# Token-major activations from transposes of hT, a nineteenth row buffer, and the last four expert rows gathered in halves

### What is the reference?

```python
def peer_ffn(h, w_q, sub_keys, expert_u, expert_v):
    ...
        q = jnp.einsum('cd,de->ce', xc, w_q).astype(jnp.float32).reshape(C, PEER_HEADS, 2, half)
        s = jnp.einsum('chpk,pnk->chpn', q, sub_keys.astype(jnp.float32))
        sv, si = lax.top_k(s, K)
        cand = sv[:, :, 0, :, None] + sv[:, :, 1, None, :]
        ...
        top_v, top_pos = lax.top_k(cand, K)
        eid = jnp.take_along_axis(cand_id, top_pos, axis=-1)
        gate = jax.nn.softmax(top_v, axis=-1)
        u = expert_u[eid]
        act = jax.nn.gelu(jnp.einsum('cd,chkd->chk', xc, u).astype(jnp.float32), approximate=False)
        vv = expert_v[eid]
        y = jnp.einsum('chk,chkd->cd', (gate * act).astype(vv.dtype), vv)
...
        h2 = rmsnorm(x, norm2_g[l]) * (1.0 + sc2) + sh2
        x = x + g2 * peer_ffn(h2, peer_wq[l], peer_subkeys[l], peer_u[l], peer_v[l])
    return rmsnorm(x, final_g)
```

### What does the change do?

The activations for the dots are made by transposing `hT` back on TensorE and copying the result out on ScalarE; the four broadcasts of scale and shift rows, the copies of them and the multiplications and additions by them on VectorE are removed. The two areas that are now adjacent give one row buffer more, of 19, which is free from the start. The first three expert sums stand ahead of the second tile's query, the queries stand behind other numbers of rows, and tile 0 of the second head's query is computed with tile 1. The last four rows are gathered as separate halves, `u` and `v`.

```diff
-EARLY = [0, 1, 2, 3, 4, 5, 6, 7, 17, 8]
-EARLY_ROWS, ROWS, ONCE = len(EARLY), 18, 17
-ROWS_BEFORE_QUERY = {1: 4, 2: 10, 3: 18, 4: 29, 5: 40, 6: 52, 7: 64}
-ROW_JOINS = {14: (9, 1), 20: (10, 2), 30: (11, 3), 42: (12, 4), 54: (13, 5), 66: (14, 6), 79: (15, 7), 80: (16, 7)}
+EARLY = [0, 1, 2, 18, 3, 4, 5, 6, 7, 17, 8]
+EARLY_ROWS, ROWS, ONCE = len(EARLY), 19, 17
+ROWS_BEFORE_QUERY = {1: 6, 2: 14, 3: 23, 4: 33, 5: 43, 6: 54, 7: 65}
+ROW_JOINS = {17: (9, 1), 26: (10, 2), 36: (11, 3), 47: (12, 4), 58: (13, 5), 70: (14, 6), 82: (15, 7), 83: (16, 7)}
...
+PARTED, V_LANDS_AS = EXPERTS_EACH - 4, 12
...
+        areaB = sb("areaB", 9728)
         areaA = sb("areaA", 8216)
-        areaB = sb("areaB", 9728)
...
+        areas_seam = nc.alloc_sbuf_tensor_at("areas_seam", [P, UNIT], F32, offset=start["areaB"] + 4 * 8192)
...
-            return B3 + t + 2 * (k // 4)
+            return (BX, 1)[k // 4]
...
+        def v_arrived(n):
+
+            m = n - V_LANDS_AS
+            return row_in[ROW_OF[m]], 16 * (USE_OF[m] + 1)
...
+            def back_transposes(t):
+
+                for k in range(KC):
+                    pe.wait_ge(hT_act, HT_LAST + KC * t + k + 1 if k % 4 else HT_LAST + KC * t + k + 4)
+                    last = nc.tensor.transpose(ps[:, last_bank(t, k), (k % 4) * P:(k % 4 + 1) * P],
+                                               hT[:, k, t * P:(t + 1) * P], c_("ident"))
+                    if k % 4 == 3:
+                        last.then_inc(h_T, 1)
...
+            def expert_sums(n0, n1):
...
+                    if n >= PARTED:
+                        pe.wait_ge(*v_arrived(n))
...
             wo2_part(1, 1).then_inc(unit_done, 1)
-            broadcast_half(3, 0)
+            transposes_of(0)
             wo2_part(3, 1).then_inc(unit_done, 1)
-            broadcast_half(3, 1)
-            transposes_of(0)
+            back_transposes(0)
             wo2_part(0, 1).then_inc(unit_done, 1)
-            broadcast_half(4, 0)
             wo2_part(2, 1).then_inc(unit_done, 1)
-            broadcast_half(4, 1)
-            pe.wait_ge(hT_act, HT_LAST + KC)
-            query_tile(1, 0)
+            expert_sums(0, 2)
+            pe.wait_ge(h_ready, 2)
             transposes_of(1)
+            expert_sums(2, 3)
             first_query(1).then_inc(unit_done, 1)
...
             first_scores(1).then_inc(s_mm, 1)
+            back_transposes(1)
...
-            done = 0
+            done = 3
             for h in range(1, HEADS):
...
-            row_copy(3, scale_row)
             hT_tile(0)
+
+            def h_copy(t):
+
+                for b in range(2):
+                    act.wait_ge(h_T, 2 * t + b + 1)
+                    A(xn[:, t, 512 * b:512 * b + 512], ps[:, last_bank(t, 4 * b), :], ACT.Identity).then_inc(h_ready, 1)
+
+            h_copy(0)
+            A(stat[:, 46:47], c_("ones", 0, 1), ACT.Exp)
...
             gate_exp(0)
+            A(stat[:, 62:63], c_("ones", 0, 1), ACT.Gelu)
+            weigh(0)
+            weigh(1)
             A(stat[:, 46:47], c_("ones", 0, 1), ACT.Sqrt)
-            row_copy(4, shift_row)
...
             A(stat[:, 46:47], c_("ones", 0, 1), ACT.Gelu)
+            weigh(2)
             hT_tile(1)
...
+            h_copy(1)
...
-            for n in range(EXPERTS_EACH):
+            for n in range(3, EXPERTS_EACH):
                 weigh(n)
...
+            halves = experts.rearrange("e (h d) -> (e h) d", h=2)
             pool.wait_ge(rows_open, 1)
-            for n in range(EXPERTS_EACH):
+            for n in range(PARTED):
...
+            def gather_u(n):
+
+                pool.wait_ge(row_used, ROW_BEFORE[n] + 1)
+                pool.indirect_dma_start(row[ROW_OF[n]][:, 0:D], None, halves,
+                                        bass.IndirectOffsetOnAxis(ap=part_idx[0][:, n - PARTED:n - PARTED + 1], axis=0))\
+                    .then_inc(row_in[ROW_OF[n]], 16)
+
+            def gather_v(n):
+
+                pool.wait_ge(row_used, n - V_LANDS_AS + 1)
+                pool.indirect_dma_start(row[ROW_OF[n]][:, D:2 * D], None, halves,
+                                        bass.IndirectOffsetOnAxis(ap=part_idx[1][:, n - PARTED:n - PARTED + 1], axis=0))\
+                    .then_inc(v_arrived(n)[0], 16)
+
+            gather_u(PARTED)
+            gather_u(PARTED + 1)
+            gather_u(PARTED + 2)
+            gather_v(PARTED)
+            gather_u(PARTED + 3)
+            gather_v(PARTED + 1)
+            gather_v(PARTED + 2)
+            gather_v(PARTED + 3)
...
-            spread(3, modT[:, 80:88])
-            spread(4, modT[:, 72:80])
...
+                if (h, t) == (HEADS - 1, 1):
+                    final = slice(NT * TOPK - 4, NT * TOPK)
+                    for n in range(2):
+                        own(V.tensor_scalar(part_f[n], pick[1][:, final], 2.0, float(n), ALU.mult, ALU.add))
...
             less_maximum(0)
-            scale(0)
+            dve.wait_ge(h_ready, 2)
+            dot_product(0)
+            normalise_gates(0)
             last_attention_residual(1, 0)
+            dot_product(1)
             last_attention_residual(1, 1)
-            shift(0)
+            dot_product(2)
             dve.wait_ge(sq_sum, 3)
             last_mean(1)
             last_norm(1)
-            dot_product(0)
-            normalise_gates(0)
-            for n in range(1, 8):
+            for n in range(3, 9):
                 dot_product(n)
...
                 if n == TOPK - 1:
-                    scale(1)
-                    shift(1)
+                    dve.wait_ge(h_ready, 4)
```

More of the change, by code:

```diff
@@ L93 @@
     USE_OF.append(ROW_OF.count(ROW_OF[_n]))
+PARTED, V_LANDS_AS = EXPERTS_EACH - 4, 12
+assert all(ROW_OF.index(ROW_OF[_n], _n) == _n and ROW_OF[_n] not in ROW_OF[_n + 1:]
+           for _n in range(PARTED - V_LANDS_AS, EXPERTS_EACH - V_LANDS_AS))
 HT_LAST = 16
@@ L154, in build @@
         spare = sb("spare", UNIT)
-        scale_row = [areaB[:, 8192:8704], areaB[:, 8704:9216]]
-        shift_row = [areaB[:, 9216:9728], areaA[:, 0:512]]
+        areas_seam = nc.alloc_sbuf_tensor_at("areas_seam", [P, UNIT], F32, offset=start["areaB"] + 4 * 8192)
+        assert start["areaA"] == start["areaB"] + 4 * 9728
         modT = sb("modT", 96)
@@ L193, in build @@
         row = ([cut(areaB, r * UNIT, UNIT) for r in range(3)] + slot + [spare[:, :]]
-               + [mT_flat[:, :], query_w[0]] + query_w[1:] + [hT_flat[:, :], diag_gate[:, :]])
+               + [mT_flat[:, :], query_w[0]] + query_w[1:] + [hT_flat[:, :], diag_gate[:, :], areas_seam[:, :]])
         def second_half(u):
@@ L272, in build @@
         pool_T = cut(areaA, 3072, 4, T)
-        diag2 = mod_sum[:, 4 * T:4 * T + D]
         score = [cut(areaA, 4096 + 512 * (h % 4), 512) for h in range(HEADS)]
@@ L293, in build @@
         idx = sb("idx", NT * SLOTS, U32)
+        part_buf, part_at = sb("part_buf", 8, U32), sb("part_at", 8)
+        part_idx, part_f = [part_buf[:, 4 * n:4 * n + 4] for n in range(2)], [part_at[:, 4 * n:4 * n + 4] for n in range(2)]
         shift_part = sb("shift_part", T)
@@ L338, in build @@
         s_mm, s_ready = sem("s_mm"), sem("s_ready")
-        wo2_first, q_first_mm, q_first, s_first_mm, s_first = (sem("wo2_first"), sem("q_first_mm"), sem("q_first"),
-                                                               sem("s_first_mm"), sem("s_first"))
+        wo2_first, first_mm = sem("wo2_first"), sem("first_mm")
+        h_T, h_ready = sem("h_T"), sem("h_ready")
         x_first, raw_T, raw_hT = sem("x_first"), sem("raw_T"), sem("raw_hT")
@@ L583, in broadcast_half @@
                     pe.wait_ge(row_ready, 2 * n + h)
-                mm(ps[:, row_bank(n, h), :], c_("ones"), (diag2 if n == 4 else diag)[:, 512 * h:512 * h + 512], start=True,
+                mm(ps[:, row_bank(n, h), :], c_("ones"), diag[:, 512 * h:512 * h + 512], start=True,
                    stop=True).then_inc(row_mm, 1)
@@ L1033, in raw_transposes @@
                 last.then_inc(raw_T, 1)
[L1035 to L1042, removed]
             def first_query(t, ks=range(KC)):
@@ L1063, in first_scores @@
                 return last
+            def expert_sums(n0, n1):
+                for n in range(n0, n1):
+                    t = n // TOPK % NT
+                    pe.wait_ge(spread_ready, n + 1)
+                    if n >= PARTED:
+                        pe.wait_ge(*v_arrived(n))
+                    first, final = n in (0, TOPK), n >= EXPERTS_EACH - 2 * TOPK and n % TOPK == TOPK - 1
+                    for b in range(2):
+                        last = mm(ps[:, B3 + 2 * b + t, :], spread_w[n // FEW % 2][:, n % FEW, :],
+                                  row[ROW_OF[n]][:, D + 512 * b:D + 512 * b + 512], start=first, stop=final)
+                        if n == EXPERTS_EACH - 1:
+                            last.then_inc(y_done, 1)
+                    if n < EXPERTS_EACH - 1:
+                        last.then_inc(row_used, 1)
             raw_transposes(0)
@@ L1067, in _ @@
```

(99 more changed lines are left out.)

### What does the profiler show before the change?

The page is one execution under the profiler, slowest core; times in us unless marked ns, Lnnn a source line. Parts: engine busy times, 40 slices in busy tenths (PEclk is TensorE's granted clock), DMA queues, the critical chain, the costliest instruction groups (busy, mean ns, idle before and its releaser), DMA issues.

```text
span 1252.2 us, 14923 instructions
## 1 busy us (share of the span) xinstructions
PE 1117.5 (89%) x4792; PEld 734.4 (59%) x4792; DVE 865.3 (69%) x1929; ACT 481.5 (38%) x1118; POOL 467.6 (37%) x356
## 2 busy tenths in 40 slices
PE   3999999999999998999999999887877968778775
PEld 3899899749999998875665555333322323223222
DVE  6585568546888888756996866858668486585555
ACT  2225152044333335533535343433433334334344
POOL 0133343013544552302434555454543535444410
PEclk9999999999999998999999999999898999999999
DMA  9656675564667865464999999999999999999994
GB/s 382 258 212 238 278 269 181 223 235 165 272 274 296 326 277 202 178 260 164 374 397 395 422 421 420 421 421 421 421 421 422 421 422 421 420 421 422 422 422 181
DMA packets 57231, 413.10 MB, mean 330 GB/s; under 512 B 6480, under 2 KB 6480, under 8 KB 7120
## 3 DMA queue, kind: packets, MB, share of 16 engines
q0 software_dynamic: 40752, 296.24, 57.6%
q1 hardware_dynamic: 16272, 115.83, 23.7%
q10 hardware_dynamic: 144, 0.26, 0.1%
HBM read 411.26 MB, written 1.05 MB: 329 GB/s over the span
## 4 chain that ended last, share of the span: by engine, by line
PE 57%; DMA 28%; DVE 8%; ACT 4%; issue 2%; SPq 0%; POOL 0%; ACTq 0%; DVEq 0%; POOLq 0%
PE ps L1117 14%; DMA areaB<-in_experts,idx 11%; PE ps L508 6%; PE ps L510 6%; PE ps L509 6%; DMA ring<-in_experts,idx 6%; DMA gate_area<-in_experts,idx 6%; PE ps L549 5%; PE ps L495 4%; DMA small<-in_experts,idx 3%; PE ps L1000 2%; PE ps L769 2%; PE ps L615 2%; DMA areaB<-in_mod_w 2%; PE ps L475 1%
## 5 line engine op out<-in xcount | busy, mean ns | idle before, releaser
L1445 ACT ACTIVATE act<-now 128x1 f32<-128x1 f32 x256 | 50.9, 199 | 263.2 <-DVE now L2257 261.5
L1117 PE MATMUL ps<-areaB,mod_sum 128*128 128x512 f32 x248 | 123.3, 634 | 27.8 <-ACT mod_sum L1452 27.7
L1537 POOL TENSOR_TENSOR w_lo<-ring,w_hi 128x512 fp32r<-128x512 f32 x41 | 98.3, 2412 | 58.3 <-ACT w_hi L1216 58.1
L1702 DVE SCALAR_TENSOR_TENSOR mod_sum<-mod_ring,cols,mod_sum 128x256 f32<-128x256 f32 x280 | 118.9, 499 | 0.0
L1593 POOL DMA_INDIRECT areaB<-in_experts,idx x62 | 67.9, 1096 | 131.6 <-PE ps L1117 66.4
L1452 ACT ACTIVATE mod_sum<-small,act 128x128 f32<-128x128 f32 x256 | 102.8, 402 | 23.2
L1117 PE MATMUL ps<-ring,mod_sum 128*128 128x512 f32 x204 | 100.0, 617 | 11.7 <-ACT mod_sum L1452 11.7
L1117 PEld LDWEIGHTS ps<-areaB,mod_sum 128*128 128x128 f32 x248 | 46.7, 199 | 101.3 <-ACT mod_sum L1452 57.5
L1713 DVE TENSOR_TENSOR w_lo<-ring,w_hi 128x1536 fp32r<-128x1536 f32 x41 | 88.1, 2173 | 25.1 <-ACT w_hi L1216 25.1
L2257 DVE CUSTOM_DVE_ANT_0 areaB<-areaB,xn 128x1024 f32<-128x1024 f32 x62 | 75.2, 1223 | 42.1 <-DMA areaB<-in_experts,idx 41.8
L1117 PE MATMUL ps<-gate_area,mod_sum 128*128 128x512 f32 x168 | 83.8, 627 | 19.2 <-ACT mod_sum L1452 19.2
(11 more groups left out here) (414 smaller groups left out, 2498.2 us busy)
## 6 DMA issues: line engine op xcount, KB each, us to landing
ring<-in_stream SPq DMA_DIRECT2D x75, 1024.0 KB, 5.9
mod_ring<-in_mod_w POOLq DMA_DIRECT2D x24, 1024.0 KB, 6.5
mod_ring<-in_mod_w SPq DMA_DIRECT2D x18, 1024.0 KB, 6.2
gate_area<-in_mod_w SPq DMA_DIRECT2D x3, 1024.0 KB, 13.3
areaB<-in_mod_w SPq DMA_DIRECT2D x3, 1024.0 KB, 23.2
gate_area<-in_stream SPq DMA_DIRECT2D x3, 1024.0 KB, 12.9
small<-in_small SPq DMA_DIRECT2D x1, 1352.0 KB, 28.8
x_sb<-in_x SPq DMA_DIRECT2D x1, 1024.0 KB, 9.0
```

Of the source, the lines that this page charges most:

```text
L1117: last = mm(ps[:, B3 + 2 * t + b, :], spread_w[n // FEW % 2][:, n % FEW, :], row[ROW_OF[n]][:, D + 512 * b:D + 512 * b + 512], start=first ...
L1537: nc.gpsimd.tensor_tensor(w_lo[s][:, HALF:], slot[s][:, HALF:], w_hi[s][:, HALF:].bitcast(F32), ALU.subtract).then_inc(lo_pool, 1)
L1702: ins = V.scalar_tensor_tensor(out=o[n], in0=w, scalar=vec[:, k:k + 1], in1=o[n], op0=ALU.mult, op1=ALU.add)
```

### How fast was the old version?

| | before |
|---|---|
| time, median of 3 runs | 1250.68 us (1250.18 to 1251.14) |
| profiled execution: its own time, its span | 1253.91 us, 1252.2 us |
| TensorE matmul | 1117.5 us, 89% |
| VectorE | 865.3 us, 69% |
| ScalarE | 481.5 us, 38% |
| GpSimd | 467.6 us, 37% |
| DMA | 413.10 MB, mean 330 GB/s |

### What happened to the run time?

The edit hardly moved the run time (+0.23%).

| | before | after |
|---|---|---|
| time, median of 15 runs each | 1250.45 us (1247.38 to 1254.02) | 1253.56 us (1250.85 to 1254.03) |
| profiled execution: its own time, its span | 1253.91 us, 1252.2 us | 1254.01 us, 1252.2 us |
| first gather issued | 582.25 us | 576.35 us |
| first residual behind the last sum | 1243.96 us | 1243.92 us |
| TensorE matmul, VectorE | 1117.5 us, 865.3 us | 1112.5 us, 860.8 us |

The changed kernel is slower: the ratio is 1.0023, with a 95% interval of 1.0015 to 1.0030, which is 3 us. The two spans are equal because the profiled execution of the kernel before is 3.5 us above its median. It was 2.6 us behind after 55 us already (the same VectorE instruction stands at 55.1 us before and at 52.5 us after); its granted clock from 25 to 50 us was 0.80 against 0.93.

The account below looks back on a forecast made before the run. The prediction took DMA to bound the kernel from the first gather on. Regaining 5.5 to 6.5 us early and 1.5 us at the end, together about 7.5 us, turned 1250.7 into 1243.2 us, range 1240.0 to 1247.5 us.

Parts of the forecast that it names:

- DMA bounds the stage, engine time counts only where it starves the transfers: From the first gather on: transfers at 421 GB/s set the time; engines count only when starving them or after the last landing.
- 5.5 to 6.5 of the 6.6 us lost early come back: Four early slow stretches lose 6.6 us; an extra buffer and earlier sums were to regain 5.5 to 6.5 us.
- The rival named: Queries behind more rows, weight buffers joining later: if TensorE lags, transfers starve per query, about 1254 us; slower had 0.06.
- 1.5 us at the end by the halves: At the last row: with `u` sent ahead the sum waits for `v` alone, saving 1.5 us of 2.4 us.
- The first gather isn't moved: At the start of the gathers: no shift expected, since scores and routing ahead of it stay.

### Why was the prediction wrong?

The forecast was 1243.2 us, 0.6% faster. Measured was 1253.56 us against 1250.45 us, 0.23% slower.

The main cause is a wait in GpSimd's queue. The load of the final scale row stands in that queue ahead of gather 32 and waits for the broadcast of the gate row, which TensorE makes behind the fourth head's query. The change moved that query from behind 18 rows to behind 23, and it gave GpSimd buffers earlier, so GpSimd came to the load sooner and stood there for 17.95 us, while the transfers fell to 48 GB/s in one stretch of 10 us. With the load and its wait put 96 steps later, and nothing else altered, the changed kernel took 1241.86 us, 11.7 us less, and the same stretch ran at 423 GB/s. The same move in the kernel before changed nothing (ratio 0.9995), because GpSimd reached the load there only at 666.42 us, with the broadcast done. The Trainium skill, "PSUM — Partial Sum Buffer", section "Engine vs sequencer instructions", states that GpSimd's queue is strictly first in, first out; the trace agrees, with gather 32 issued 0.30 us behind the load, though with the load moved it was issued into its buffer at 651.23 us.

Point by point:

- **"DMA bounds the stage, engine time counts only where it starves the transfers": right.** From 760 to 1160 us both kernels move 421 GB/s, and the removed broadcasts and row operations (TensorE 1117.5 to 1112.5 us, VectorE 865.3 to 860.8 us) bought nothing that shows there. What they are worth alone no run shows.
- **"5.5 to 6.5 of the 6.6 us lost early come back": the step that failed.** It looked at buffers and at the sums that free them, and not at what else stands in the queue that issues the gathers. The early shortages did go, but the stall cost 8.9 + 3.0 us in two stretches. The wait was to be seen in the kernel before, on the line ahead of the load, and that line is changed: `pool.wait_ge(row_mm, 12)` becomes `pool.wait_ge(row_mm, 8)`. Without the stall the step was too high as well: with the load moved and the last four rows gathered whole, the stage is 656.5 us against 660.1 us of the kernel before with only the two areas swapped, 3.6 us (the times are 1241.93 and 1246.18 us, 4.3 us apart), as one shortage stays, behind the third head's query (326 GB/s from 640 to 650 us). How the nineteenth buffer, the earlier sums and the removed work share in this was not tried.
- **The rival named, that queries behind more rows starve the transfers: right in its outcome by luck, wrong in its cause.** It said 1254 us by row buffers that join late and starve the transfers at three queries; the later query did play a part, but by delaying the one broadcast that the load waits for. With the load moved, GpSimd did wait 7.95 us for a buffer during the fourth head's query, but three gathers were queued by then and the transfers kept 423 GB/s.
- **"1.5 us at the end by the halves": right in the mechanism, not shown in the time.** The sum no longer waits for the dot, and the last three sums follow one another on TensorE. With the load moved, the end is about 1.2 us shorter with halves in the one pair of profiles, yet halves and whole rows took 1241.86 and 1241.93 us, and the runs can't tell a difference of 1 us.
- **"The first gather isn't moved": wrong, by chance of the profile and by the layout.** It went from 582.25 to 576.35 us. Some 3.4 us of this are the one execution: in the kernel before with only the load moved, which touches nothing ahead of the gathers, the first gather came at 578.80 us. The rest is the order of two areas in memory: swapped in the kernel before alone, the first gather came at 576.13 us and the time fell by 0.33% (0.19 to 0.46). The prediction had no term for it.

The sum as the runs show it, each term from a pair of single profiles: 2.7 us gained by the layout, about 3.6 us by buffers, earlier sums and less work, about 1 us perhaps by the halves, 12.1 us lost by the stall (stage 667.6 against 655.5 us): 4.8 us slower, where the medians give 3.1 us, with 1.9 to 3.8 us in the interval. The difference is of the size by which executions of one kernel vary.

### What carries over to other kernels?

When a change lets a queue run ahead, read everything that stands in that queue, and not only the instructions the change is about: a wait that was free because the engine came late becomes a stall when it comes early. Put loads that are needed much later behind their wait at a place where the wait has long been met; here one moved load turned 0.23% slower into 0.7% faster, of which the layout has 0.33%. And where a change moves buffers, time the layout alone, or its effect is booked to something else.

### What did the runs show of the hardware that was not expected?

The rate of float32r matmuls in a stage that the change doesn't touch depended on the order of two areas in the on-chip memory: one started every 119.1 ns with the old order and every 116.7 to 116.9 ns with the new, at a granted clock of 0.99 to 1.00 from 310 to 483 us. No run shows why.

The rows of the end land 2.47 us apart until the last, although the queue has nearly run dry. With whole rows and the load moved, the last four dots start at 1221.74, 1224.20, 1226.67 and 1229.14 us, each released by its row's landing, while the window of that time reads:

```profile
1220.00:1230.00 10.00, 8.89 (x20) 3.35 (x19) 4.56 (x7) 3.40 (x12) 0.00 (x0) 1.00 0.20 85
```

The mean share of the 16 DMA engines is 0.20 and they move 85 GB/s. This looks as if most engines had finished their parts and a row counts as landed only with the slowest; it is read from these lines alone and was not tried. It means that 421 GB/s, a mean, does not date the last landing.
